# Reordering the first value projection of a hybrid decoder layer: where split products, token norms and the convolution stand in four instruction streams

**Profile.** How to read it: one execution, slowest core, us unless ns; L and a number is a source line. 1 busy time by engine, 2 the same in 40 slices (tenths; PEclk the granted TensorE clock), 3 DMA queues, 4 the chain that set the end, 5 groups by cost and what they waited for, 6 DMA issues and landing times.

```text
span 499.7 us, 9244 instructions; the slowest of 8 cores (497.2 to 499.7 us)
## 1 busy us (share of the span) xinstructions
PE 487.2 (97%) x3986; PEld 474.0 (95%) x3986; DVE 207.0 (41%) x500; ACT 114.3 (23%) x239; POOL 55.1 (11%) x62
## 2 busy tenths in 40 slices
PE   9899979999999999999999999999999999999995
PEld 9899979999999998888999989999999999999995
DVE  2678657546575381412415084553321111110155
ACT  1323441213232421203121145410111111000033
POOL 3011325000332564000000000000000000000000
PEclk9999989999999999999999999999999999999999
DMA  7998723421534333130404078547988888898841
GB/s 228 313 342 284 273 85 127 170 85 64 185 100 114 132 127 105 41 129 7 164 1 170 1 248 304 217 169 253 276 308 280 306 281 308 277 317 276 269 139 42
DMA packets 16924, 93.90 MB, mean 188 GB/s; under 512 B 3060, under 2 KB 4212, under 8 KB 6772
## 3 DMA queue, kind: packets, MB, share of 16 engines
q1 hardware_dynamic: 15172, 87.81, 52.0%
q0 software_dynamic: 1280, 4.20, 2.7%
q10 hardware_dynamic: 432, 1.31, 0.9%
HBM read 91.72 MB, written 1.60 MB: 187 GB/s over the span
## 4 chain that ended last, share of the span: by engine, by line
issue 66%; PE 9%; DVE 8%; DMA 8%; POOLq 4%; POOL 2%; ACT 2%; SPq 1%; DVEq 0%; ACTq 0%
PE pre L541 5%; DMA place_v_sb<-w_pieces 4%; PE acc L565 3%; DMA place_a_sb<-cache_k,page_rows_sb 3%; POOLq L449 2%; DVE sq_sum_pre_sb L1081 2%; POOLq L452 2%; DVE dec_part_sb L1137 2%; POOL place_a_sb L448 1%; POOL x_lo_sb L425 1%; DVE place_g_sb L1101 1%; DVE place_k_sb L1101 1%; DVE place_s_sb L1326 1%; DMA place_a_sb<-cache_v,page_rows_sb 1%; ACT place_k_sb L889 1%
## 5 line engine op out<-in xcount | busy, mean ns | idle before, releaser
L541 PE MATMUL pre<-w_hi_sb,x_hi_sb 128*128 128x256 f32 (+1 forms) x384 | 110.7, 288 | 5.2 <-POOL x_lo_sb L425 3.7
L541 PE MATMUL pre<-w_lo_sb,x_hi_sb 128*128 128x256 f32 (+1 forms) x384 | 108.8, 283 | 0.0
L541 PE MATMUL pre<-w_hi_sb,x_lo_sb 128*128 128x256 f32 (+1 forms) x384 | 108.7, 283 | 0.0
L565 PE MATMUL acc<-place_n_sb,w_sb 128*128 128x129 f32 (+1 forms) x768 | 89.3, 275 | 0.0
L565 PEld LDWEIGHTS acc<-place_n_sb,w_sb 128*128 128x128 f32 x768 | 87.6, 191 | 0.6 <-issue 0.3
L541 PEld LDWEIGHTS pre<-w_hi_sb,x_hi_sb 128*128 128x128 f32 x384 | 73.1, 190 | 5.9 <-POOL x_lo_sb L425 4.1
L541 PEld LDWEIGHTS pre<-w_hi_sb,x_lo_sb 128*128 128x128 f32 x384 | 73.2, 191 | 0.0
L541 PEld LDWEIGHTS pre<-w_lo_sb,x_hi_sb 128*128 128x128 f32 x384 | 73.0, 190 | 0.0
L565 PE MATMUL acc<-place_a_sb,w_sb 128*128 128x129 f32 x352 | 40.1, 274 | 0.0
L565 PEld LDWEIGHTS acc<-place_a_sb,w_sb 128*128 128x128 f32 x352 | 39.7, 191 | 0.0
L565 PE MATMUL acc<-place_a_sb,w_wide_sb 128*128 128x129 f32 x288 | 33.0, 274 | 0.0
(11 more groups left out here) (310 smaller groups left out, 589.2 us busy)
## 6 DMA issues: line engine op xcount, KB each, us to landing
w_sb<-w_pieces SPq DMA_DIRECT2D x51, 1024.0 KB, 6.1
w_wide_sb<-w_pieces SPq DMA_DIRECT2D x25, 1024.0 KB, 5.6
place_v_sb<-w_pieces SPq DMA_DIRECT2D x2, 1024.0 KB, 19.1
place_g_sb<-x_pre SPq DMA_DIRECT2D x4, 512.0 KB, 12.2
w_sb<-w_pieces ACTq DMA_DIRECT2D x1, 1024.0 KB
place_k_sb<-x_pre SPq DMA_DIRECT2D x2, 512.0 KB, 10.0
place_h_sb<-x_own SPq DMA_DIRECT2D x1, 568.0 KB, 8.8
place_a_sb<-x_pre SPq DMA_DIRECT2D x1, 512.0 KB, 16.4
```

The costliest lines, as they stand in the source:

```text
L541: mm = nc.tensor.matmul(pre[:, n % 2, 0:2 * c].rearrange("p (b c) -> p b c", b=2), xp[:, j, k, :], wp[:, k:k + KD + 1:KD, 0:c], start=(k = ...
L565: mm = nc.tensor.matmul(acc[:, g % ACC, b * n:(b + 1) * n], weights(p)[:, tile, :], x, start=(starts and t == 0), stop=(ends and t == len( ...
```

**Timings so far.**

- median of 3 timed runs: 517.4 us (501.96 to 517.66)
- the profiled execution's own time: 501.48 us
- its span, slowest core: 499.7 us (cores 497.2 to 499.7)
- PE busy: 487.2 us, 97%
- DVE busy: 207.0 us, 41%
- ACT busy: 114.3 us, 23%
- POOL busy: 55.1 us, 11%
- granted TensorE clock, mean of each core: 0.991 to 0.997

**Task.**

```python
xn = rmsnorm(h, g_mix)
proj = xn @ w_in          # 1024 -> mq mk mv mo mi mf cb cc cx sq sk sv gates
i_pre = mi + b_if[:4];  log_f = log_sigmoid(mf + b_if[4:])
# mLSTM over chunks: needs k, v, i, f of all tokens before
xc = cc * cx
full = concatenate([conv0, xc]);  conv = sum(conv_w[j] * full[:, j:j + T] for j in range(3))
yc = cb * conv
# then stick-breaking attention, branch projections, gates, w_out, MLP, embedding gate
```

**Modification.** Four kinds of moves, in the streams of TensorE, ScalarE and VectorE; no arithmetic is added or removed. TensorE: `cb 0` goes between blocks 3 and 4 and `cb 1` between blocks 4 and 5, and the sums of blocks 4 and 5 go into the middle of the pieces `sq 1` and `cb 0`. ScalarE: for each block the factor comes first, then the square of the next block, then the rounding, then the copy of the block before. VectorE: the sums of squares of blocks 4, 5 and 6 come behind the scaling of the block before, the sum of block 1 comes ahead of half the decode product. And the two `take_conv` and the spreading of the decode query (`v_rep`) come behind log f and the split of the next weights.

```diff
@@ -608,16 +608,14 @@
                 turn_dec("mv", 0, m0)
                 piece("sq", 0, sums=3)
                 first_window(2)
-                pre_sums(4)
-                piece("sq", 1)
+                piece("sq", 1, sums=4)
                 first_window(3)
-                pre_sums(5)
+                piece("cb", 0, sums=5)
                 first_window(4)
                 pre_sums(6)
-                piece("cb", 0)
+                piece("cb", 1)
                 first_window(5)
                 first_window(6)
-                piece("cb", 1)
                 piece("g", 0)
                 pe.wait_ge(sem("log_f_ready"), 1)
                 lf = log_f[:, :, :].rearrange("p j h -> p (j h)")
@@ -903,34 +901,17 @@
                 nc.scalar.activation(x_hi[:, NPRE], own_normed[:, :, :], ACT.Copy).then_inc(sem("own_rounded"), 1)
                 round_weights(0)
                 square_window(0)
+                rms_window(0)
                 take_block("mv", 0, NPRE)
-                rms_window(0)
                 round_window(0)
                 square_window(1)
-                take_block("mv", 0, 0)
-                rms_window(1)
-                square_window(2)
-                round_window(1)
-                square_window(3)
-                rms_window(2)
-                round_window(2)
-                take_block("mv", 0, 1)
-                square_window(4)
-                rms_window(3)
-                round_window(3)
-                square_window(5)
-                take_block("mv", 0, 2)
-                rms_window(4)
-                round_window(4)
-                square_window(6)
-                take_block("mv", 0, 3)
-                rms_window(5)
-                round_window(5)
-                take_block("mv", 0, 4)
-                rms_window(6)
-                round_window(6)
-                take_block("mv", 0, 5)
-                take_block("mv", 0, 6)
+                for j in range(1, NPRE):
+                    rms_window(j)
+                    if j + 1 < NPRE:
+                        square_window(j + 1)
+                    round_window(j)
+                    take_block("mv", 0, j - 1)
+                take_block("mv", 0, NPRE - 1)
 
                 sc.wait_ge(sem("raw_all"), 1)
                 softplus_of_minus_abs(f_abs[:, :, :], raw[:, :, H:2 * H], sem("log_ready"))
@@ -1177,11 +1158,11 @@
                 take("mo", 1)
                 weigh_dec("mv", 0, 0)
                 take_factor(0)
+                sum_window(1)
                 weigh_dec("mv", 0, 1)
                 nc.vector.tensor_tensor(dec_if[:, :, :], w_if[:, :, :], x_dec[:, :].unsqueeze(2).to_broadcast([P, KD, 2 * H]), ALU.mult)
                 dve.drain()
                 nc.vector.tensor_reduce(dec_if_sum[:, :], dec_if[:, :, :].rearrange("p k c -> p c k"), AX.X, ALU.add).then_inc(sem("dec_if_ready"), 1)
-                sum_window(1)
                 take_factor(1)
                 take_if(0)
                 normalise(1)
@@ -1192,17 +1173,17 @@
                 take_conv_in(1)
                 sum_window(3)
                 take_if(1)
-                sum_window(4)
                 normalise(3)
                 take("sq", 0)
-                sum_window(5)
+                sum_window(4)
                 take_if(2)
                 normalise(4)
-                sum_window(6)
                 take_dec("mv", 0, own["mv"][:, 0:2, DEC], m0)
+                sum_window(5)
                 take("sq", 1)
                 take_if(3)
                 normalise(5)
+                sum_window(6)
                 take_if(4)
                 normalise(6)
 
@@ -1233,13 +1214,7 @@
                     nc.vector.tensor_tensor(conv_sum[:, n:n + 2, :], conv_sum[:, n:n + 2, :], scale(NT), ALU.mult)
                 dve.drain()
                 take_if(6)
-                take_conv(0)
-                take_conv(1)
-
-                dve.wait_ge(acc_read, GROUP["sq", 1] + 1)
-                for n in range(H):
-                    op = nc.vector.tensor_scalar(v_rep[:, n, :], ones[:, :], own["sq"][:, n, DEC:DEC + 1], None, ALU.mult)
-                op.then_inc(sem("q_rep_ready"), 1)
+
                 dve.drain().then_inc(sem("raw_all"), 1)
 
                 nc.vector.tensor_scalar(f_neg[:, :, :], raw[:, :, H:2 * H], -1.0, 0.0, ALU.mult, ALU.max)
@@ -1254,6 +1229,12 @@
                 nc.vector.tensor_tensor(log_f[:, 0:NPRE + 1, :], log_f[:, 0:NPRE + 1, :], valid, ALU.mult)
                 dve.drain().then_inc(sem("log_f_ready"), 1)
                 split_weights(1)
+                dve.wait_ge(acc_read, GROUP["sq", 1] + 1)
+                for n in range(H):
+                    op = nc.vector.tensor_scalar(v_rep[:, n, :], ones[:, :], own["sq"][:, n, DEC:DEC + 1], None, ALU.mult)
+                op.then_inc(sem("q_rep_ready"), 1)
+                take_conv(0)
+                take_conv(1)
                 take_gates(0)
 
                 dve.wait_ge(sem("if_summed"), 1)
```

**Effect.** Faster: a run takes 1.0% less time than it did.

The changed kernel takes 1.0% less: the ratio to the kernel before is 0.990, 95% interval 0.9874 to 0.9926.

What follows compares the result with a forecast made beforehand. TensorE was taken to bound the kernel: waits of 3.7 and 0.6 us plus 1.3 to 1.7 us of clock, about 5.8 us, less 0.8 for small waits, gave 501.5 - 5.0 = 496.5 us, between 493.5 and 501.0.

Steps and rivals of the forecast that it cites:

- what the prediction took to hold block 4: ScalarE made block 4's factor (62.16 us) only after a copy at 61.88 that waited for VectorE; factor ahead of copy cures it.
- within 2%: Whole kernel: chance 0.91 that the time changes by less than 2%; faster by over 2% 0.06, slower 0.03.
- the sum beside it: Whole kernel: 501.5 - 5.0 = 496.5 us, the forecast time from the added gains.
- the 2.8 us wait: TensorE's longer wait, for the rest of block 4, part of 3.7 us for blocks 4 and 6; claimed to close.
- a wait of 0.6 us: TensorE's wait for a sum of squares; claimed to be closed by the moved sum of block 1.
- How the waits close: Rest of block 4 at about 66.5 us (wanted 68.6), of block 6 at about 78.3 (wanted 78.4); both waits close.
- Some tenths: Small wait of TensorE expected to remain for the sum of block 6.
- The lower clock: TensorE after the longer wait: granted clock 0.86 in a stretch of 12.5 us, costing some 1.3 to 1.7 us more.
- Log f: After the last scaling: log f ready at about 84.2 us, a microsecond ahead of TensorE, with the convolution's products behind it.
- The margin of the sums behind it: After log f: the products moved behind it delay the following sums by 2 us, against 4 us of room.
- The 0.8 us taken off for small waits: Whole forecast: 0.8 us subtracted from the gain of about 5.8 us, leaving 5.0.
- unreduced sum of 5.8: Gain of about 5.8 us from block waits, the wait for a sum of squares and lower clock, before the 0.8 us.

**Why the prediction was right or wrong.**

The forecast was 496.5 us, 5.0 less than 501.5, in a range of 493.5 to 501.0; the runs took 496.3 to 498.1 us, 1.0% less than before (interval 0.74 to 1.26%). The main cause is the one named, that TensorE no longer waits for the preparation of token blocks: between two fixed marks of its stream (the spreading of the decode sums and the first sum of log f), which enclose the same products, the stage went from 39.3 us on most cores to 34.5 on all. Mainly two moves did it: TensorE's plain pieces between the blocks, alone 39.3 to 36.4 us, and VectorE's sums of squares behind work that was ready, of which one moved line alone gave 37.1 us. The step that failed is what the prediction took to hold block 4. These lines of the kernel before (core 3, timeline) show it:

```profile
58.67 1.04 ACT L889 ACTIVATE place_k_sb<-place_g_sb 128x1024 f32<-128x1024 f32 x1
59.75 1.96 DVE L1081 TENSOR_REDUCE sq_sum_pre_sb<-place_k_sb 128x128 f32<-128x1024 f32 x1 [1.74 <-ACT place_k_sb L889]
61.63 0.16 DVE L1159 TENSOR_TENSOR if_raw_sb<-pre,place_h_sb 128x8 f32<-128x8 f32 x1
62.16 0.34 ACT L824 ACTIVATE m<-m,eps_sb 128x128 f32<-128x128 f32 x1
```

- **The chances.** 0.91 was given to "within 2%", a band that holds no change as well as the 1% gain of the sum beside it. The measured 1% lies in it, but well clear of zero. The sum was the better statement.
- **What held block 4.** The prediction had it that the 2.8 us wait goes since ScalarE makes the factor ahead of the copy. That step is wrong. With only ScalarE's order put back the stage took 34.5 us, as in the changed kernel. With nothing but one VectorE line moved in the kernel before (the sum of squares of block 5 behind the scaling of block 4) it went from 39.3 to 37.1 us and the kernel gained 0.5% (ratio 0.9951, 0.9934 to 0.9969). ScalarE's copy of block 2, at 61.88 us, waited for VectorE to read that block's i and f columns (61.63), and VectorE stood before them, idle for 1.74 us and then busy for 1.96, at the sum of block 5, whose squares ScalarE had not yet made. The copy was only the messenger, and the factor of block 4 (62.16) came behind it. The forecast for block 4 came out although this step was wrong, since the change moves VectorE's sum as well: that part is luck. ScalarE's order is worth about 0.6 us, at blocks 1 and 2. There the prediction credited the moved sum of block 1 alone with closing a wait of 0.6 us; with that sum moved and ScalarE's order put back, TensorE waited 0.6 to 0.9 us for the sum of block 2 instead. The Trainium skill, page "PSUM — Partial Sum Buffer", section "Engine vs sequencer instructions", says that the queues of ScalarE, VectorE and GpSimd are strict first in, first out. The trace agrees: a column read of 0.16 us, whose block had been done for 2.8 us, sat behind that sum.
- **How the waits close.** Right in time, to half a microsecond: predicted were block 4's rest at 66.5 us and block 6's at 78.3. Measured were 65.2 and 77.3 on a core that passed the first mark at 49.5 us; the prediction's core had it at 51.6, less the 0.6 us to be won before it, so 1.5 us are to be added: 66.7 and 78.8. Some tenths were left for the sum of block 6, measured 0.2. It takes both sides. TensorE's order alone gave 36.4 us, all other moves without it 37.3 us where the clock held, together 34.5. Each alone leaves waits, 1.9 and 2.6 us, that the other closes.
- **The lower clock.** Counted as 1.3 to 1.7 us beside the waits. For a core where it fell the sum is right, but on most it was not a loss of its own: one core of the kernel before kept full clock and took the same 39.3 us, with 4.7 us of waits instead of 3.4 to 3.7. The end of the stage was set by the preparation, and slower products only filled a wait. Where the slower products last longer than the wait that they fill, the clock does cost: one core, with a granted clock of 0.73 between 62.5 and 75 us where six had 0.86, took 40.0 us, and in the changed kernel with TensorE's order put back the cores where it fell took 1.4 us more than the two where it held.
- **Log f.** Forecast to be ready a microsecond ahead of TensorE, it was 0.6 ahead, and with the convolution put back in front of it TensorE waits 0.5 us. That move is worth 0.9 us, 0.65 of it between the marks. The margin of the sums behind it held: up to the transposing of the gates TensorE took 9.2 us, as before.
- **The 0.8 us taken off for small waits.** A mis-sized term: within the stage it was 0.2. The stage's 4.8 us and the 0.6 us before it make 5.4 us; the mean of the eight cores fell by 5.6 (498.8 to 493.2), against an unreduced sum of 5.8. The slowest core can hide part of it: in the profiled execution one core waited 2.0 us for weights split late behind gathered pages, its clock fell to 0.87 in a stretch of 13 us, and it took 3.7 us longer behind the marks than the mean of the others.

**What to carry to other kernels.**

When a wait ends with an engine that had itself been waiting, follow the chain to an engine that was idle in front of something nobody needed yet: that line's place is the fault, not the line next to the wait. In a pipeline over several engines put the reads that free a buffer or release another engine ahead of work for a later block whose input is not there yet, and put a stretch of independent TensorE work between every two blocks. To judge such a change take a fixed pair of marks in the bounding engine's stream, core by core: here it resolved 0.65 us on all cores where the runs' times could not.

**What the runs showed of the hardware.**

The same wait does not bring the same clock. In the changed kernel with TensorE's order put back every core waited 2.1 us for the same sum; on two cores the granted clock stayed at 1.00, on six its mean between 62.5 and 75 us was 0.86 to 0.91. In the kernel before, a wait of 2.8 us left one core in eight at full clock. Both levels are to be seen in the kernel before, right behind that wait (core 3, TensorE; the granted clock was 0.50 from 68.6 to 70.6 us and 1.00 from 71.6):

```profile
69.19 0.42 PE L541 MATMUL pre<-w_hi_sb,x_lo_sb 128*128 128x264 f32 x1
...
69.41 0.42 PE L541 MATMUL pre<-w_hi_sb,x_hi_sb 128*128 128x264 f32 x1
...
71.57 0.28 PE L541 MATMUL pre<-w_lo_sb,x_hi_sb 128*128 128x264 f32 x1
...
71.69 0.28 PE L541 MATMUL pre<-w_hi_sb,x_lo_sb 128*128 128x264 f32 x1
```

Products of 264 columns start every 0.22 us at first (1.2 GHz) and every 0.12 us later (2.4 GHz). The Trainium skill, page "TensorE: Matmul & The Clock Gate", section "Wait — 56ns, not 53.3ns?", has a start every N/1.2 ns at the lower level and N/2.4 plus about 2.5 ns at the upper, by which an estimate for 264 columns is 220 and 112 ns. The first agrees with the trace; the second is some 7% below its 0.12 us, and here the measured 0.12 holds.
